# Moving a mixture-of-experts combine and gather between other TensorE products, and reordering three weight loads

**Profile.** The page is one execution under the profiler, slowest core; times in us unless marked ns, Lnnn a source line. Parts: engine busy times, 40 slices in busy tenths (PEclk is TensorE's granted clock), DMA queues, the critical chain, the costliest instruction groups (busy, mean ns, idle before and its releaser), DMA issues.

```text
span 1136.9 us, 13420 instructions
## 1 busy us (share of the span) xinstructions
PE 1075.3 (95%) x5494; PEld 534.1 (47%) x5494; DVE 310.9 (27%) x558; ACT 179.2 (16%) x310; POOL 89.4 (8%) x48
## 2 busy tenths in 40 slices
PE   8999999999999999999989898989898989999994
PEld 5889946445354444535343433434352525353531
DVE  3483955322121212122121121212020212112114
ACT  3242101111111011202020101110111111111101
POOL 4675400000000000000000000000000000000002
PEclk9999999999999999999999999999999999999998
DMA  9963387879999999999999999999999999999993
GB/s 352 333 212 112 128 327 278 364 309 418 428 380 428 428 427 430 426 430 427 429 429 428 430 428 429 428 430 425 431 426 429 429 428 429 428 429 427 428 428 140
DMA packets 52347, 436.16 MB, mean 384 GB/s; under 512 B 5920, under 2 KB 15904, under 8 KB 25856
## 3 DMA queue, kind: packets, MB, share of 16 engines
q1 hardware_dynamic: 45792, 428.67, 90.9%
q10 hardware_dynamic: 6528, 7.09, 1.8%
HBM read 431.78 MB, written 3.97 MB: 383 GB/s over the span
## 4 chain that ended last, share of the span: by engine, by line
PE 62%; DMA 25%; DVE 3%; issue 1%; POOL 0%; ACT 0%; DVEq 0%; SPq 0%; POOLq 0%
PE bank L895 28%; DMA old_rooms<-w_down 13%; PE bank L921 11%; DMA ring<-w_down 11%; PE bank L832 8%; PE bank L572 4%; PE bank L702 2%; DVE xy L1583 1%; DMA xy<-x_tok 1%; PE bank L757 1%; PE bank L989 1%; PE bank L876 1%; PE bank L840 1%; PE bank L991 1%; PE bank L843 1%
## 5 line engine op out<-in xcount | busy, mean ns | idle before, releaser
L895 PE MATMUL bank<-ring,xg 128*64 128x512 f32 x1536 | 338.7, 593 | 0.0
L895 PEld LDWEIGHTS bank<-ring,xg 128*64 128x64 f32 x1536 | 107.0, 137 | 206.6 <-issue 199.7
L921 PE MATMUL bank<-ring,act_t 128*64 128x512 f32 x720 | 163.1, 597 | 22.6 <-DMA ring<-w_down 22.6
L1547 DVE TENSOR_SCALAR gate_c<-bank 128x512 f32<-128x512 f32 x32 | 22.1, 692 | 411.0 <-PE bank L895 411.0
L895 PE MATMUL bank<-old_rooms,xg 128*64 128x512 f32 x496 | 111.7, 592 | 0.0
L921 PEld LDWEIGHTS bank<-ring,act_t 128*64 128x64 f32 x720 | 48.7, 136 | 121.1 <-issue 81.7
L832 PEld LDWEIGHTS bank<-onehot,hid 128*128 128x128 f32 x720 | 85.9, 196 | 12.2 <-issue 12.2
L1535 DVE SCALAR_TENSOR_TENSOR oo_lo<-oo_raw,gate_s,oo_hi 128x512 fp32r<-128x512 f32 x32 | 24.0, 752 | 247.2 <-ACT oo_hi L1112 247.2
L832 PE MATMUL bank<-onehot,hid 128*128 128x128 f32 x720 | 88.8, 283 | 0.0
L1191 POOL TENSOR_TENSOR rstd<-veps,minus_half 128x1 f32<-128x1 f32 x6 | 3.3, 546 | 985.5 <-DVE veps L1360 985.5
L1170 POOL TENSOR_TENSOR w_parts<-ring,w_parts 128x1024 fp32r<-128x1024 f32 x27 | 74.4, 2759 | 50.8 <-ACT w_parts L1025 50.8
(11 more groups left out here) (210 smaller groups left out, 836.7 us busy)
## 6 DMA issues: line engine op xcount, KB each, us to landing
ring<-w_gu SPq DMA_DIRECT2D x90, 2048.0 KB, 32.9
ring<-w_down SPq DMA_DIRECT2D x44, 2048.0 KB, 27.4
old_rooms<-w_gu SPq DMA_DIRECT2D x30, 2048.0 KB, 31.5
old_rooms<-w_down SPq DMA_DIRECT2D x14, 2048.0 KB, 26.0
ring<-w_in SPq DMA_DIRECT2D x13, 1024.0 KB, 14.6
ring<-w_gu SPq DMA_DIRECT2D x12, 1024.0 KB, 5.2
ring<-w_out SPq DMA_DIRECT2D x4, 1024.0 KB, 6.4
old_rooms<-w_down SPq DMA_DIRECT2D x4, 1024.0 KB, 7.2
```

Of the source, the lines that this page charges most:

```text
L895: mm = pe.matmul(bank[2 * a + n][64 * hf:64 * hf + 64, :], xg[:, c, 64 * a:64 * a + 64], w[:, col:col + 512], start=False, stop=(c == KC - 1))
L921: mm = pe.matmul(bank[b][64 * hf:64 * hf + 64, :], act_t[:, a, c % 4, 64 * (c // 4):64 * (c // 4) + 64], w[:, c % run, hf * 512:(hf + 1) * ...
L1547: dve.tensor_scalar(gate_c[:, :], bank[2 * a][:, :], LIMIT, None, ALU.min).then_inc(gate_ready, 1)
```

**Starting point.**

| | before |
|---|---|
| median of 3 runs | 1138.77 us (1137.6 to 1140.56) |
| the profiled execution, its own time | 1138.98 us |
| its span in the trace | 1136.9 us |
| TensorE matmuls busy | 1075.3 us, 95% of the span |
| VectorE, ScalarE busy | 310.9 us, 179.2 us |
| HBM read, written | 431.78 MB, 3.97 MB; 383 GB/s over the span |
| what the DMA engines move from about 340 us to about 1110 us | 426 to 430 GB/s, every slice |
| chain that ended last | PE 62%, DMA 25%, VectorE 3% |

**Computes.**

```python
def moe(x2, w_router, b_router, w_gu, b_gu, w_down, b_down):
    logits = x2 @ w_router + b_router            # (384, 32)
    top_vals, top_idx = lax.top_k(logits, 4)
    gates = jax.nn.softmax(top_vals, axis=-1)
    ...
    def expert_block(tok, e):
        xb = x_pad[tok]                          # gather of the block's tokens
        gu = xb @ w_gu[e] + b_gu[e]              # 1024 -> 2048
        gate, up = gu[:, :1024], gu[:, 1024:]
        gate = jnp.minimum(gate, 7.0)
        up = jnp.clip(up, -7.0, 7.0)
        h = (up + 1.0) * gate * jax.nn.sigmoid(1.702 * gate)
        return h @ w_down[e] + b_down[e]         # 1024 -> 1024
    # each block's rows times their gate, added onto the rows of their tokens (combine)
h = layer_norm(alpha * x + token_mixer(x)); y = layer_norm(alpha * h + moe(h))
```

**Change tried.** SyncE: the second pair's off-cycle down pieces (16 to 19) are loaded after its gate-up runs 0 to 10 and before runs 12 and 14, instead of after all of them. TensorE: the combine of a pair and the next gates leave the place between two pairs and run inside the next pair's first gate-up product, three of the six banks and a wait ahead of chunk 4, three and the gates ahead of chunk 6; the gather of the next pair's tokens runs between the two down products (in the first pair it stays behind both); the first pair's overflow tables go inside its first down product. ScalarE and VectorE follow that order: the gathered tokens are copied in halves, VectorE's additions begin the next pair, and the bias rows of the down product have a tile of their own (`sel_down`). The combine uses the banks 2, 3, 4 twice.

```diff
-        comb_banks = (0, 1, 2, 3, 4, 2)
+        comb_banks = (2, 3, 4, 2, 3, 4)
...
             def second_pieces(ea, eb):
 
-                for j, units in runs:
+                aside = [run for run in runs if run[0] in LATE]
+                cycled = [run for run in runs if run[0] not in LATE]
+                ahead = sum(second_fill(j) + units <= 2 * WIDE - PARTS for j, units in cycled)
+                for j, units in cycled[:ahead] + aside + cycled[ahead:]:
                     if j == LATE[0]:
                         sp.wait_ge(piece_used, MIX_PIECES + LATE[0] + 1)
                         sp.wait_ge(tab_ready, 1)
...
-                mm.then_inc(gathered, 1)
+                    if c % 4 == 3:
+                        mm.then_inc(gathered if c == KC - 1 else gathered_low, 1)
...
+            def upper_and_combine(p):
+                pe.wait_ge(xg_ready, 2 * p + 1)
+                combine(p - 1, range(NT))
+
+            def combine(p, parts, then_gates=None):
+
+                pe.wait_ge(oo_lo_ready, 2 * p + 2)
+                for i in parts:
+                    if i >= NT:
+                        pe.wait_ge(y_added, 6 * p + i - 2)
+                    t, hf = i // 2, i % 2
+                    pe.matmul(bank[comb_banks[i]][:, :], gt[:, t * 128:(t + 1) * 128], oo_hi[:, hf, :],
+                              start=True, stop=False)
+                    pe.matmul(bank[comb_banks[i]][:, :], gt[:, t * 128:(t + 1) * 128], oo_lo[:, hf, :],
+                              start=False, stop=True).then_inc(comb_mm, 1)
+                if then_gates is not None:
+                    pe.wait_ge(onehot_ready, 2 * then_gates + 1)
+                    gates()
...
                 if not first:
                     pe.wait_ge(sel_ready, p + 1)
-                    pe.wait_ge(y_added, 6 * p - 4)
                     gate_up_bias(0)
-                pe.wait_ge(xg_ready, 2 * p + 1)
-                gate_up(0, turn, odd, {4: upper_tokens} if first else {})
+                pe.wait_ge(xg_ready, 1 if first else 2 * p)
+                gate_up(0, turn, odd, {4: upper_tokens} if first else
+                        {4: lambda: upper_and_combine(p), 6: lambda: combine(p - 1, range(NT, 2 * NT), p)})
...
-                down(0, turn, odd, {4: lambda: transpose_act(1, p, 2 if first else DN_RUN)})
+                down(0, turn, odd, {4: lambda: transpose_act(1, p, 2 if first else DN_RUN)}
+                     | ({2: overflow_tables} if first else {}))
                 if last:
                     sums_so_far(4, 5)
-                if first:
-                    overflow_tables()
+                elif not first:
+                    pe.wait_ge(onehot_ready, 2 * p + 2)
+                    gather()
                 pe.wait_ge(act_t_ready, 2 * p + 2)
                 down(1, turn, odd, {})
-                if not last:
-                    if first:
-                        pe.wait_ge(tab_ready, 1)
+                if first:
+                    pe.wait_ge(tab_ready, 1)
                     pe.wait_ge(onehot_ready, 2 * p + 2)
                     gather()
...
-                pe.wait_ge(oo_lo_ready, 2 * p + 2)
-                for i in range(2 * NT):
-                    ...
-                pe.wait_ge(onehot_ready, 2 * p + 3)
-                gates()
```

More of the change, by code:

```diff
@@ L238, in build @@
         sel = sb("sel", [3 * E, 2, SLOTS], BF16)
+        sel_down = sb("sel_down", [3 * E, 2, SLOTS], BF16)
         gate_2 = sb("gate_2", [128, NT, 2])
         gate_s = sb("gate_s", [128, 1])
-        kept = (KC + 2 * H) * T + 3 * NT * DR - (4 * D + 3 * T + SLOTS + 3 * 512 - NT * 128 + 2 * NT + 1) - 2 * PW
+        kept = (KC + 2 * H) * T + 3 * NT * DR - (4 * D + 3 * T + 2 * SLOTS + 3 * 512 - NT * 128 + 2 * NT + 1) - 2 * PW
         with ExitStack() as gap:
@@ L283, in build @@
             sem, ("counts_in", "cnt_mm", "more_ready", "cum_mm", "ov_ready", "ov_mm", "tab_ready"))
-        onehot_ready, sel_ready = sem("onehot_ready"), sem("sel_ready")
+        onehot_ready, sel_ready, sel_down_ready = sem("onehot_ready"), sem("sel_ready"), sem("sel_down_ready")
         gathered_low = sem("gathered_low")
@@ L903, in down @@
                 for hf in range(2):
-                    pe.matmul(bank[b][64 * hf:64 * hf + 64, :], sel[:, a, :],
+                    pe.matmul(bank[b][64 * hf:64 * hf + 64, :], sel_down[:, a, :],
                               biasp[:, 2 * FF + hf * 512:2 * FF + (hf + 1) * 512], start=True, stop=False)
@@ L953, in pair @@
                 gate_up_bias(1)
-                gate_up(1, turn, odd, {4: lambda: transpose_act(0, p, 2 if first else DN_RUN)} | ({2: count_before, 6: by_expert} if first else {}))
+                gate_up(1, turn, odd, {4: lambda: transpose_act(0, p, 2 if first else DN_RUN)}
+                        | ({2: count_before, 6: by_expert} if first else {}))
                 pe.wait_ge(act_t_ready, 2 * p + 1)
-                if first:
-                    pe.wait_ge(ov_ready, 1)
+                pe.wait_ge(sel_down_ready, p + 1)
                 if last:
                     sums_so_far(2, 3)
-                down(0, turn, odd, {4: lambda: transpose_act(1, p, 2 if first else DN_RUN)})
+                down(0, turn, odd, {4: lambda: transpose_act(1, p, 2 if first else DN_RUN)}
+                     | ({2: overflow_tables} if first else {}))
                 if last:
                     sums_so_far(4, 5)
-                if first:
-                    overflow_tables()
+                elif not first:
+                    pe.wait_ge(onehot_ready, 2 * p + 2)
+                    gather()
                 pe.wait_ge(act_t_ready, 2 * p + 2)
                 down(1, turn, odd, {})
-                if not last:
-                    if first:
-                        pe.wait_ge(tab_ready, 1)
+                if first:
+                    pe.wait_ge(tab_ready, 1)
                     pe.wait_ge(onehot_ready, 2 * p + 2)
                     gather()
-                pe.wait_ge(gt_ready, 2 * p + 2)
                 if last:
+                    pe.wait_ge(gt_ready, 2 * p + 2)
                     for hf in range(2):
@@ L982, in pair @@
                                       start=False, stop=True).then_inc(comb_mm, 1)
-                    return
-                pe.wait_ge(oo_lo_ready, 2 * p + 2)
-                for i in range(2 * NT):
[L986 to L992, removed]
-                pe.wait_ge(onehot_ready, 2 * p + 3)
-                gates()
             pair(None)
@@ L1114, in pair @@
             def pair(p, first=False, last=False):
-                if first:
-                    copy_gates(1)
+                copy_gates(p + 1)
                 for a in range(2):
@@ L1138, in pair @@
                             high_outputs(p, hf, last)
[L1139 to L1144, removed]
+                    if a == (1 if first else 0) and not last:
+                        for i in range(2):
+                            act.wait_ge(gathered if i else gathered_low, p + 2)
+                            act.copy(xg[:, 4 * i:4 * i + 4, :].rearrange("p k n -> p (k n)"), bank[6 + i][:, :])\
+                                .then_inc(xg_ready, 1)
             pair(0, first=True)
@@ L1429, in rows_of, with down_rows_of @@
                                 .to_broadcast([3 * E, 2, SLOTS])).then_inc(sel_ready, 1)
+            def down_rows_of(n):
+                dve.tensor_copy(sel_down[:, :, :], sel_all[:, bass.ds(2 * n, 2)].unsqueeze(2)
+                                .to_broadcast([3 * E, 2, SLOTS])).then_inc(sel_down_ready, 1)
             dve.wait_ge(x_in, 16)
@@ L1536, in low_outputs, with add_outputs, pair @@
                                              oo_hi[:, hf, :].bitcast(F32), ALU.mult, ALU.subtract).then_inc(oo_lo_ready, 1)
-            def pair(p, first=False, last=False):
+            def add_outputs(p, first):
+                for i in range(2 * NT):
+                    t, hf = i // 2, i % 2
+                    o = slice(hf * 512, (hf + 1) * 512)
+                    dve.wait_ge(comb_mm, 6 * p + i + 1)
+                    if first:
+                        dve.scalar_tensor_tensor(xy[:, t, o], hid[:, t, o], ALPHA, bank[comb_banks[i]][:, :],
+                                                 ALU.mult, ALU.add).then_inc(y_added, 1)
+                    else:
+                        dve.tensor_tensor(xy[:, t, o], xy[:, t, o], bank[comb_banks[i]][:, :], ALU.add)\
+                            .then_inc(y_added, 1)
+            def pair(p, first=False, second=False, last=False):
+                if not first:
+                    add_outputs(p - 1, second)
                 if first:
@@ L1560, in pair @@
                             overflow_blocks()
+                        down_rows_of(p)
                         if not last:
@@ L1563, in pair @@
                             slots_of(p + 1)
+                    elif not last:
+                        rows_of(p + 1)
                 if first:
@@ L1572, in pair @@
```

(3 more changed lines are left out.)

**Estimate beforehand.** From about 340 us the DMA engines are full, so the weight stream's standing and TensorE's work behind the last landings count. Stream 2.1 + end backlog 2.0 = 4.1 us faster, so 1134.6 us, range 1132.3 to 1137.0 us.

**Outcome.** The kernel needs nearly the same time, 0.17% less.

| | before | after |
|---|---|---|
| median of 20 runs each | 1138.92 us (1137.59 to 1140.99) | 1137.1 us (1135.91 to 1138.03) |
| ratio to before | | 0.9983, 95% interval 0.9976 to 0.9989 |
| the profiled execution, its own time | 1138.98 us | 1136.05 us |
| its span | 1136.9 us | 1134.0 us |
| chain that ended last | PE 62%, DMA 25%, VectorE 3% | PE 62%, DMA 29%, VectorE 1% |

By the ratio the change makes the kernel 1.9 us faster, a gain that is real but within 0.3%. Things told above have to be put right: the trace shows 16 pairs, 0 to 15, and none for overflow tokens, and the stop of the weight stream near 250 us lasts 6 us, from 249 to 255, and not 5.

A forecast was written before the change was run, and what follows sets the result against it.

The forecast's parts named there:

- the stream's standing decides: From about 340 us the DMA engines are full; what counts is where the weight stream stands and TensorE's work behind the last landings.
- Nothing by itself: Second pair's load reorder: fills the 5 us stream stop at 250 us, but alone gains nothing, as the ring fills sooner.
- the gather between the down products costs the stream: Second pair: the 5.9 us gather stands before pieces 20 and 21, which come free near 314 us instead of 308.6.
- the term of 2.1 us for the stream: Third pair's loads: runs start at about 315.2, 320.1 and 325.0 us, the third 327.1 before; the stream gains about 2.1 us.
- The backlog at the end: Last down run: TensorE reaches it at 1115.6 us, its landing due at 1113.6; moving the gather ahead removes 2 us.
- the stream keeps what it gained: From the third pair's loads to the end, the weight stream keeps its gain of about 2.1 us.
- The combine is only moved: Combine, before between two pairs: its move was given no term of its own in the sum of 4.1 us.
- a lost 5.9 us in the stream: Slower case: later release of the second pair's last pieces costs 5.9 us, stop at 325 gives nothing; 1142.7 us, slower 0.05.

**Why the prediction was right in direction and too large in size.**

The forecast was 1134.6 us (1132.3 to 1137.0), 4.1 us faster, with 0.64 on a gain over 0.3% and 0.31 on a time within 0.3%. Measured were 1137.1 us against 1138.92, ratio 0.9983 (0.9976 to 0.9989): faster, but by 1.9 us and within 0.3%, at the upper edge of the range.

**The main cause.** Most of the gain comes from moving the combine out of the place between two pairs. TensorE uses no weights while it gathers and combines, so no room of the ring, the 16 places in which weights land, comes free for over 10 us; before, that stopped the weight stream for about 2.3 us at 325 us, in a kernel whose stream runs full from there to 1110 us. With the combine and the gates moved alone that stop vanished, the stream stood 2.2 us ahead, and the ratio was 0.9985 (0.9975 to 0.9994), as good as the whole change's within the intervals.

**That the stream's standing decides: right.** The forecast held that filling an early stop is worth nothing while a later one waits for TensorE. The load order alone gave 1.0005 (0.9996 to 1.0014): the stop at 250 us shrank by 3 us, and a new one of 1.9 us came near 273 us. Taking the new order out of the whole change gave 0.9981 (0.9972 to 0.9990), the same time. "Nothing by itself" is not "nothing", though. With the combine moved and the gather left behind both down products, the new order brought the stream from 2.2 to 4.0 us ahead in one trace of each; the times do not show it clear of noise (ratios 0.9985 and 0.9975, intervals overlapping).

**That the gather between the down products costs the stream: right, and larger than forecast.** It holds back the use of the second pair's pieces 20 and 21 (two of the last four weight pieces of its second expert), whose rooms the third pair's loads wait for. Counted from the first gather they came free 6.2 us later than before (314.2 - 257.1 = 57.1 us against 308.6 - 257.6 = 50.9), where I had 5.4, because the gather takes 5.85 us and the combine, in two parts inside a product, adds about 0.3. So the term of 2.1 us for the stream measured 1.6 in the middle of the span. The DMA engines stood at a share of 0.21 from 307.5 to 315 us. With the gather left behind in the second pair alone and everything else as changed, the kernel took 1134.84 us, ratio 0.9964 (0.9950 to 0.9978), and its stream stood 3.5 us ahead. The whole change gives about half of what its parts could, and by the traces this one placement is where the rest went; the intervals of the two ratios overlap by a little (0.9976 to 0.9978).

**The backlog at the end: right.** The forecast put the last landing of weights in the kernel before at 1113.6 us, one beat (the 58.75 us of the stream for a pair) behind that of the pair before, and had TensorE come 2.0 us late for it. The traces agree. The last large weight packets of the kernel before and, below, of the kernel after stand in these stretches (DMA share and GB/s at the end), with nothing but small packets behind them:

```profile
1112.40:1112.50 0.10, 0.10 (x4) 0.03 (x2) 0.00 (x0) 0.00 (x0) 0.00 (x0) 1.00 0.38 164
1112.50:1113.60 1.10, 1.10 (x8) 0.39 (x6) 0.00 (x0) 0.00 (x0) 0.00 (x0) 1.00 0.00 0
...
1111.40:1111.50 0.10, 0.10 (x4) 0.01 (x2) 0.00 (x0) 0.00 (x0) 0.00 (x0) 1.00 0.38 164
1111.50:1112.50 1.00, 0.79 (x4) 0.00 (x0) 0.00 (x0) 0.00 (x0) 0.00 (x0) 1.00 0.00 0
```

In the kernel after, TensorE waited for this landing and took the run up at 1112.55 us, 1.15 us behind the start of that stretch; in the two other kernels where it waited for the last landing the distance was 1.14 and 1.17 us. By the same distance the last landing of the kernel before came at about 1113.55 us (an estimate), and TensorE reached it at about 1115.5 (1112.04 + 3.44, the time from one down run to the next), 1.9 us later. With the gather ahead of the last down product TensorE waited for the landing instead, so this backlog was won in full.

**The step that failed: that the stream keeps what it gained.** The forecast gave it 2.1 us to the end. In the middle of the span it stood 1.6 us ahead, at the last landing only 1.0 us (1113.55 against 1112.55), or 0.5 counted from the first gather. In the last pair of the changed kernel the beat breaks: the landings of one and the same down run came 58.71 us apart and then 60.13, and the last landing of all stands 1.2 us behind the beat (1111.35 by 1042.82 + 58.7 and 9.8 us from that down run to the last). The two other kernels that have the gather between the down products up to the end and the combine moved show 1.5 us each. The four with it behind both, the kernel before among them, show 0.0 to 0.3.

The stream as a whole was not slower. During the long beat the weight queue moved 25.64 MB, in the beat before it 25.13. But in the changed kernel the DMA share falls in steps, 0.50, 0.19 and 0.04 in the three us from 1109 on, so some of the 16 engines end later than the others. The Trainium skill, "DMA: Bandwidth & Descriptors", section "Why a DMA increments its semaphore by 16 and not by 1", says that the engines of one DMA finish independently and the semaphore counts them all; the steps agree, and a landing is that of the slowest engine. What delays some engines in the last pair stays open. Two packets of instructions of 16 KB were fetched between 1040 and 1080 us, but the kernel before fetched two there as well, and its last landing kept the beat.

**The sum.** 0.5 us that the stream still had at the last landing and 1.9 for the backlog make 2.4 us, as measured in the profiled pair of executions counted from the first gather; by the ratio of all executions it was 1.9. The profiled executions alone (1138.98 and 1136.05 us) would have said 2.9; 0.5 us of that arose before the first gather. The ratio depends also on how often each kernel ran at a lower mean clock: at 0.991 the executions of the two averaged 1140.6 and 1137.6 us, 3.0 apart, but of 42 executions of the kernel before 20 ran at 0.994, with 1138.1 us, and of 20 of the changed one only 2 at that or above. Why the shares differ is open.

**"The combine is only moved": too simple.** I gave it no part of the sum beyond the early release. The gather was also what covered ScalarE's and VectorE's work on the last down output. With the gather alone moved between the down products and the combine left in place, the kernel took 1173.0 us, ratio 1.0289 (1.0267 to 1.0310): TensorE idled 3.75 us in each of 14 pairs waiting for the split output, and in 12 of them its granted clock then fell to half. This was a real way to a slower kernel, and I had not seen it; the one that I named, a lost 5.9 us in the stream, did not come. The whole change escapes it because its combine waits inside a product that has four chunks of work to do first.

**What to carry to other kernels.**

When weights go round a ring, read for each load which use frees its room, and follow the stream forward: here only the last stop before it ran full for good counted, and what was filled at an earlier one was handed back on the way there. Spread work that frees no rooms thinly between work that does, and keep it away from the products whose rooms the stream waits for at that moment; the same move may be free in thirteen pairs and cost in one, as the gather between the down products did in these traces. Before a filler is moved, ask what latency it covers: two moves that gain together may lose 3% when one is made alone.

**What the runs showed of the hardware.**

With the gather alone moved between the down products, the granted clock fell behind 12 of 14 waits of 3.75 us between two products. At the first it was 1.00 at 320 to 322 us, with TensorE idle, and 0.51 at 322 to 324 us; in a later pair combine matmuls of 512 columns started 0.43 us apart (742.94 to 743.37) instead of 0.23. The waits of up to 1.25 us that the other kernels have in each pair left it at 1.00.

It fell without a wait too. With the load order alone changed it was 0.50 from 251 to 254 us with TensorE busy all the time, right behind some 2 us of small products of 24 columns, and the down run there took 5.30 us. In the profiled execution of the kernel before, behind the same products, it stayed at 1.00 and the run took 3.60.

The Trainium skill, "TensorE: Matmul & The Clock Gate", section "Part 1: The HAM clock gate", gives 1.2 GHz for an idle array and 2.4 GHz for a busy one, and 426.7 against 215.7 ns between matmuls of 512 columns; the 0.43 us here agrees, the 0.23 is some 7% longer.

In the changed kernel the last landing came 1.2 us behind a beat that had held to 0.03 us in the pairs just before it, though the DMA engines' share was 1.01 over the last beat; with the gather behind both down products it kept the beat within 0.3 us. A landing extrapolated from a steady loop to the code behind it deserves a margin of that size. From the last large packet to the product that waits for it, 1.14 to 1.17 us passed.
